# Attention: the low part of every fourth row block made by GpSimd instead of VectorE

**Trace summary.** One profiled execution on the slowest core, in us unless ns is written; L12 is line 12 of the kernel. 1 busy time (PEld: TensorE's weight loads), 2 busy tenths in 40 slices (PEclk: granted clock), 3 DMA queues, 4 the chain that ended last, 5 costly groups with the idle time before them and its releaser, 6 DMA issues. The chain is left out here.

```text
span 2632.4 us, 49136 instructions
## 1 busy us (share of the span) xinstructions
PE 2408.7 (92%) x19345; PEld 1252.9 (48%) x19345; DVE 1591.8 (60%) x2637; ACT 1128.6 (43%) x1815; POOL 790.8 (30%) x915
## 2 busy tenths in 40 slices
PE   4999896899899996779999989799999999999999
PEld 3555544455455553345444434344444444444544
DVE  6787776222222223476499999735756747747853
ACT  6110454232223333555556558514634724715720
POOL 2012021333333333332355522101611702603502
PEclk8999897999999998889899999899999999999999
DMA  8686658699999998310112239632002011020133
GB/s 251 183 271 227 226 169 341 241 408 408 409 409 381 406 407 313 97 64 17 39 42 80 96 98 198 189 123 107 9 2 104 9 50 55 9 89 25 65 120 128
DMA packets 213450, 451.71 MB, mean 172 GB/s; under 512 B 112656, under 2 KB 122256, under 8 KB 204816
## 3 DMA queue, kind: packets, MB, share of 16 engines
q1 hardware_dynamic: 171360, 368.02, 39.3%
q0 software_dynamic: 23344, 43.67, 5.2%
q10 hardware_dynamic: 18560, 37.39, 4.1%
HBM read 371.07 MB, written 58.94 MB: 163 GB/s over the span
## 5 line engine op out<-in xcount | busy, mean ns | idle before, releaser
L2860 POOL TENSOR_TENSOR group_words<-group_words 128x1024 f16<-128x1024 f16 x64 | 153.0, 2413 | 377.4 <-PE i_pj L146 368.2
L1587 PE MATMUL m_gu<-arena,m_xT 128*32 128x256 f32 x2880 | 234.1, 390 | 6.4 <-DMA arena<-in_moe_w_up 6.4
L1667 DVE TENSOR_TENSOR m_xT<-m_xm,row_gain 128x256 f32<-128x256 f32 x89 | 38.0, 427 | 306.3 <-PE m_gu L1587 306.3
L144 PE MATMUL i_pj<-hT,group_words 128*128 128x512 f16 x384 | 146.3, 381 | 13.4 <-ACT group_words L354 7.7
L1587 PEld LDWEIGHTS m_gu<-arena,m_xT 128*32 128x32 f32 x2880 | 118.3, 112 | 66.9 <-issue 18.0
L1642 ACT ACTIVATE m_sg<-m_gu 64x256 f32<-64x256 f32 x88 | 33.6, 382 | 265.1 <-PE m_gu L1587 265.1
L144 PE MATMUL s_pj<-hT,arena 128*128 128x512 f16 x368 | 141.1, 383 | 5.8 <-issue 5.8
L146 PE MATMUL i_pj<-hT,group_words 128*128 128x512 f16 x384 | 146.3, 381 | 0.0
L145 PE MATMUL i_pj<-hT,group_words 128*128 128x512 f16 x384 | 146.3, 381 | 0.0
L145 PE MATMUL s_pj<-hT,arena 128*128 128x512 f16 x368 | 141.1, 383 | 0.0
L146 PE MATMUL s_pj<-hT,arena 128*128 128x512 f16 x368 | 140.9, 383 | 0.0
(11 more groups left out here) (642 smaller groups left out, 6632.9 us busy)
## 6 DMA issues: line engine op xcount, KB each, us to landing
arena<-in_moe_w_down SPq DMA_DIRECT2D x17, 2048.0 KB, 24.9
arena<-in_moe_w_up SPq DMA_DIRECT2D x16, 2048.0 KB, 22.3
arena<-in_moe_w_gate SPq DMA_DIRECT2D x16, 2048.0 KB, 24.5
x_tok<-in_ada_w ACTq DMA_DIRECT2D x8, 2048.0 KB, 12.3
conv_y<-in_moe_w_gate SPq DMA_DIRECT2D x7, 2048.0 KB, 28.4
conv_y<-in_moe_w_up SPq DMA_DIRECT2D x7, 2048.0 KB, 15.5
hT<-in_moe_w_gate SPq DMA_DIRECT2D x6, 2048.0 KB, 26.1
hT<-in_moe_w_up SPq DMA_DIRECT2D x6, 2048.0 KB, 22.1
```

The costliest lines, as they stand in the source:

```text
L144: nc.tensor.matmul(out, lhsT=lh, rhs=rh, start=start, stop=False)
L1587: last = nc.tensor.matmul(gu_ps[tile(j), 0:FFN // 2], lhsT=xT[:, c % 2, c // 2, :], rhs=expert_unit(k, e, part)[:, c, halves[i]], start=c ...
L1667: nc.vector.tensor_tensor(xT[:, :, :, :], xm[:, :, :, :], of_rows(shift), ALU.add).then_inc(xt_sb, 1)
L2860: return tuple(k.nc.gpsimd.tensor_tensor(k.y_U[:, t % 2, n], k.adt_parts[:, n, t, heads].unsqueeze(2).to_broadcast([P, HPG, P]), k.upto16. ...
```

**Old kernel.**

| what | before |
|---|---|
| median of 3 executions | 2631.97 us (2629.19 to 2634.11) |
| the profiled execution, its own time | 2634.09 us |
| span of its profile | 2632.4 us |
| granted TensorE clock, mean | 0.961 |
| first and last `low` of the attention stage start at | 1563.1 and 1677.3 us |
| VectorE busy from 1580 to 1600 us | 19.04 of 20 us |
| ScalarE busy in the same stretch | 17.12 of 20 us |
| GpSimd busy in the same stretch | 6.96 of 20 us |

**Task.**

```python
ATT_HEADS, ATT_KV_HEADS, ATT_HEAD_DIM = 8, 2, 128
def sparse_attention(q, k, v, q_idx, k_idx, w_idx):
    # q (B,S,H,dh), k/v (B,S,KV,dh); S = 1024, blocks of 128 queries
    topk = min(TOPK_MAX, s // 4)
    scale = ATT_HEAD_DIM ** -0.5
    ...
    # softmax(q.k * scale over the kept causal keys) @ v
```

**Patch.** For the jobs with m % 4 == 2 (one in each group of four) the low part is made by GpSimd: first the f32 rows are multiplied in place by the column, then the high part is subtracted into the f16 rows. In GpSimd's list both instructions of job m-1 stand behind the column multiply of job m. All that waits for a low part now waits for the two counters that together count the jobs so far. VectorE leaves those jobs out.

```diff
+        turned, pool_low = [k.sem(f"a_turned{i}") for i in range(slots)], k.sem("a_pool_low")
+        pool_scaled = k.sem("a_pool_scaled")
+        on_pool = lambda m: m % slots == 2
+        pool_lows = lambda m: (m + slots - 2) // slots
+
+        def wait_low(eng, m):
+
+            eng.wait_ge(row_low, m + 1 - pool_lows(m))
+            if pool_lows(m):
+                eng.wait_ge(pool_low, pool_lows(m))
+
...
-                sp.wait_ge(row_low, m + 1)
+                wait_low(sp, m)
...
                 nc.gpsimd.tensor_scalar(rs[:, s:s + 1], rs[:, s:s + 1], P_UP, None, ALU.mult).then_inc(raised, 1)
+                if m and on_pool(m - 1):
+                    n, _ = causal(tile_of(m - 1))
+                    s = (m - 1) % 4
+                    pool.wait_ge(row_high, m)
+                    nc.gpsimd.tensor_scalar(sm[:, s, 0:n], sm[:, s, 0:n], rs[:, s:s + 1], None, ALU.mult) \
+                        .then_inc(pool_scaled, 1)
+                    pool.wait_ge(pool_scaled, pool_lows(m - 1))
+                    nc.gpsimd.tensor_tensor(rows16[(m - 1) % slots][:, n:2 * n], sm[:, s, 0:n],
+                                            rows16[(m - 1) % slots][:, 0:n], ALU.subtract).then_inc(pool_low, 1)
...
                 if m >= 4:
-                    dve.wait_ge(row_low, m - 3)
+                    wait_low(dve, m - 4)
...
-                if 0 <= m + 1 < n_jobs:
+                if 0 <= m + 1 < n_jobs and not on_pool(m + 1):
                     low(m + 1)
```

More of the change, by code:

```diff
@@ L2512, in attention_stage @@
             "s_done", "masked", "exped", "inverted", "raised", "row_high", "row_low", "o_done", "o_out"))
-        turned = [k.sem(f"a_turned{i}") for i in range(slots)]
+        turned, pool_low = [k.sem(f"a_turned{i}") for i in range(slots)], k.sem("a_pool_low")
[6 more added lines that the diff above has]
+                eng.wait_ge(pool_low, pool_lows(m))
         groups = [(b, kv) for b in reversed(range(TT)) for kv in range(KV_HEADS)]
```

**After the run.** Run time went up by 0.77%.

The changed kernel takes 2651.98 us (median of 4 executions, 2650.03 to 2656.17) against 2632.19 us (median of 4, 2629.19 to 2634.11). The ratio is 1.0077, with a 95% interval of 1.0065 to 1.0089: slower by 19.8 us.

A forecast was written before the change was run, and what follows sets the result against it. The prediction took VectorE to set the attention stage's pace, with masks now waiting for GpSimd's late low parts: 13 us of width-scaled slot waits plus some 3 us for fixed starts and contention, hence +16 us, 2648 us, between 2636 and 2663.

The forecast's parts named there:

- GpSimd's durations: Attention stage, moved low part on GpSimd: subtract 2.13 us, multiply an estimated 2.7 us at 1024 columns, together 4.8 us.
- The freed slot comes late: Attention stage: the mask four jobs later waits 5.0 to 5.8 us instead of 3.9, losing 1.1 to 1.9 us per group.
- 3 us of extras: Attention stage: some 3 us added to the 13 us of slot loss for fixed starts and contention.
- the scaling: Loss per group scaled by mean width 576, or 0.56 of 1024: 16 x 0.56 x 1.5 = 13 us.
- the sum: Attention stage: 13 us of width-scaled slot loss over 16 groups plus some 3 us, hence +16 us.
- The column multiply, queued behind the two instructions: GpSimd's list, attention stage: the next column multiply holds ScalarE over the same time as the slot wait; no separate size.
- VectorE sets the pace: Attention stage: VectorE's mask, low part and next mask follow with no gap; the change takes 13 us of work off it.
- the other side: Attention stage: masks run far enough ahead to hide the wait, VectorE loses 13 us of work, 2619 us; faster 0.06.

**Why the prediction was right.**

It said 2648 us, in a range of 2636 to 2663, and the kernel took 2652 us (19.8 us slower, ratio 1.0077, 1.0065 to 1.0089).

The main cause is the length of GpSimd's piece. For one job in four GpSimd needs a multiply and a subtract, 2.87 + 2.27 = 5.14 us at 1024 columns, for what VectorE does in one instruction of 1.27 us, and the pipeline leaves it only as long as VectorE takes for low part, mask and low part. At 896 columns that stretch was 3.38 us before and became 5.21 us. The run that shows it: with GpSimd's multiply taken out, and its place and every wait and counter between engines kept, the kernel took 2636.2 us, 3.2 us over the kernel before, so 16.6 of the 19.8 us went with it.

Point by point:

- *GpSimd's durations, estimated from other stages (2.7 and 2.13 us at 1024 columns)*: right, a little low; they were 2.87 and 2.27 us. At 128 columns the pair still takes 1.06 us, where an estimate in proportion to the width gives 0.64 us. The Trainium skill, "GPSIMD Engine Reference", section "Engine selection", puts two-input elementwise work on GpSimd at about twice VectorE's time; this trace shows 2.27 us on GpSimd for the subtract alone against 1.27 us on VectorE for multiply and subtract together, 1.8 times as long.
- *The freed slot comes late and the mask four jobs on waits, 1.1 to 1.9 us for each group of four jobs at 1024 columns, scaled by the width to 13 us in all, and 3 us of extras*: the wait is there, 1.92 us at 896 columns and 17.0 us in 11 waits. Its size was off because the loss did not shrink in proportion to the width. For the two groups at 1024 columns the sum has 3.0 us, and 2.1 us were lost, as the first group, which finds all slots empty, lost none; at 896 columns it has 2.6 us, and 3.3 were lost; at 512 columns, where GpSimd's pair took 2.79 us, it has 1.5 us, and 2.7 were lost. Over the 16 groups the stage grew by 21.6 us, 1.35 us a group, where the sum with its 3 us of extras had 1.0. That the total came so near is in part luck: the 3 us rested on no measured row, and they filled part of what the scaling had missed.
- *The column multiply, queued behind the two instructions, holds ScalarE over the same time*: right, and stronger than the text had it. ScalarE waited 21.4 us for it, beside the 17.0 us of VectorE. With nearly the same GpSimd work on memory that nobody reads, so that only this queue was left, the kernel still took 2646.4 us. With the multiply moved between the two instructions it took 2653.3 us, with a fifth slot for the rows 2654.1 us: taking away one of the two waits alone brings nothing.
- *VectorE sets the pace, and the other side would be 13 us of relief, 2619 us*: wrong as a statement on the stage. With the moved low parts left out altogether the kernel took 2630.4 us (ratio 0.9995, 0.9985 to 1.0005), though VectorE had 10.8 us less to do. Before the change VectorE was busy 31.0 of 33 us at n = 896 and 768, but TensorE 30.6, and with VectorE at 85% TensorE stood at 94%. Gapless rows on one engine were read as "the limit"; the row of its neighbours had to be read as well. The forecast didn't suffer, because its sum compared two lengths and took no credit for relief.
- *Missing in the sum*: the transpose of the late rows. TensorE's value products wait for it (28.5 instead of 15.6 us), and the next scores stand behind them. With slot and queue both mended (the moved multiply and the fifth slot together) the kernel still took 2659.0 us; VectorE then waited 21.1 us for scores, and letting the value products run one job later brought 11.2 us back, while the same edit in the kernel before changed nothing (2632.0 us). A slower clock and low parts drawn out by GpSimd's subtract, about 3 us, were part of those 2659.0 us. In the changed kernel itself the share of this path looks small, as VectorE's waits for scores grew only from 7.1 to 8.2 us, but no run separates it from the other two.
- *What stays open*: with slot, queue and value products all mended 14.9 us were still lost. ScalarE then waited 21.9 us for transposes to free the four slots of the f16 rows, against 5.9 us in the kernel before with the later value products; no run gave it a fifth one.

**What to carry to other kernels.**

Before moving work to an idle engine, compare the time of the moved piece there with the distance to the first wait for it, and read what stands behind it in that engine's own list: here 5.14 us against some 3.9 us (both at 1024 columns) lost 20 us, although the engine was idle for 70% of the span. Then ask what relief is worth by leaving the work out for one run; where the next engine is busy for as large a share, here 93% beside 94%, it can be nothing. And when a late result is needed by several waits, mending one shows no change, which is no proof that it wasn't a cause.

**What the hardware showed.**

- TensorE's clock made part of the damage in some runs. With slot and queue both mended, TensorE once waited 2.06 us for a transpose, and its next nine matmuls of 512 columns followed one another at 0.43 us instead of 0.22 us, which is the lower level, 1.2 GHz. The granted clock over the stage was 0.96 before, 0.93 after the change, 0.89 with the fifth slot and 0.87 with both edits. In the changed kernel the part with n = 896 and 768 had 1.00, as before the change, and it still grew from 37.8 to 44.2 us, so the clock is not the main cause.
- VectorE and GpSimd hold each other up, in one pairing and not in another. GpSimd's column multiply of 128x1 takes 0.21 us, and 1.03 us when VectorE's two-input low part at 896 columns has begun just ahead of it. A multiply of 128x896 on GpSimd took 3.50 us instead of 2.54 us when it began 0.2 us behind a low part of 1024 columns. The other way round, with slot and queue both mended, VectorE's low part took 1.69 us instead of 1.15 us when it began during GpSimd's subtract (1594.50 in 1593.36 to 1595.25), so it was drawn out by the time left to the subtract's end, less about 0.2 us. But a low part that began during GpSimd's multiply of the rows took 1.15 us as ever (1588.20 in 1586.41 to 1588.96, in the changed kernel). The Trainium skill, "SBUF — State Buffer", section "Who interferes with whom", says that the port pair which the two share is an exclusive lock, that a VectorE instruction with two inputs in SBUF contends with a GpSimd instruction that reads SBUF, and that the order of issue decides which of them is blocked. The first three cases agree with it; the last one doesn't, within what GpSimd's spans in a profile are worth, and the measured row decides for this pairing.
- This contention is small beside the cause: in the changed kernel VectorE's low parts at 896 columns lasted 1.15 us in the mean, against 1.13 to 1.15 us before the change, and GpSimd's subtract at 1024 columns took 2.27 us, against 2.13 us when its multiply was left out.
